# A DeltaNet scan with gate rows, k·k, k·q and inverse blocks kept or loaded, token factors folded, and a layer norm affine moved

### What does this kernel compute?

```python
# spatial gate, per 128-token chunk
v  = layernorm(gelu(zv), ln_g, ln_b)             # over the 128 of a head
y  = gelu(zu) * (einsum('hij,bnjhd->bnihd', ws, v) + bs)
# DeltaNet, per chunk and direction (g: cumulated log decay)
decay = exp(where(i >= j, g_i - g_j, -inf))
A  = where(i > j, beta_i * (k k^T) * decay, 0) + I
u, w = solve(A, [v * beta, k * beta * exp(g)])
qk = where(i >= j, (q k^T) * decay, 0)
v_new = u - w @ S
o     = (q * exp(g)) @ S + qk @ v_new
S     = S * exp(g_last) + (k * exp(g_last - g))^T @ v_new
```

### What does the change do?

- `grow` and `decay_args` on VectorE go. The log decays, already transposed in `gsT`, are stored to memory (`g_rows`) and loaded back spread over all partitions as `Gb`, 256 KB a cell. POOL adds the mask, ScalarE exponentiates with a per-token bias that holds the factor of beta and of the norm of k (`U`, `W`), and `Em` is the exponential of `Gb` itself.
- `kk` in the scan goes: the k·k of L585 is kept whole in `kkf`. `kq` runs in pair-steps 0 and 1 only and is kept in `kqf`; the later pair-steps have the same chunks with the directions exchanged.
- `transpose_blocks`, `others`, `init_blocks` and the zeroing of `Rm` go: `XiT`, the transpose of `Xi`, is written by VectorE, and both are stored into zero-filled arrays in memory (`full_r`, `full_o`, 2 MB each), in pieces of 128 bytes; whole blocks are loaded as `RO`, 1 MB a pair-step, double buffered in the second buffers of `raw` and `whi`. The zero fill is eight 512 KB stores by POOL during slots `WIN + 1` to `WIN + 4`.
- The factors of a token leave `v_evac` and `vs_step` (gone). POOL makes a scaled k for `ks_step`, ScalarE a scaled k for `s_step`.
- The layer norm's gain goes to the output of `spatial`; its offset, through four matmuls with ones (`bs_mm`), into the bias `bsb`. POOL's two passes go.
- The second buffers are taken, so slot `WOUT + 1` is loaded only when the scan no longer needs them, and the halves of slots `WOUT` and `WOUT + 1` change places.
- Lists are reordered: the square root of the norms of k before the gates' exponentials, cumulated decays before the k·k of slot 4, the gate rows' transposes within slot 5, weights' slots among the substitution rounds, `spatial` within pair-step 0.

```diff
 SP
-    xi_done -> inv_rows<-Xi -> xb (8 loads)          # after WOUT + 1
+            load(WIN + 8, ...)
+            sp.wait_ge(kkf_done, TT)
+            for b in range(NB):
+                sp.dma_start(io["kk_rows"][blk], kkf[blk, :, :, blk]...)
+            sp.wait_ge(gs_done, 1)
+            8 x sp.dma_start(gsi[own(d, b)], gsT[...])   # was on ScalarE
+            2 x sp.dma_start(io["g_rows"][d], gsT[...])
+            load(WIN + 9, ...)
+            sp.wait_ge(g_stored, 32)
+            load_gates(0)
+            load(WIN + 10), load(WIN + 11), load(WOUT)
+            sp.wait_ge(xi_done, 1)
+            sp.wait_ge(zero_stored, 8 * 16)
+            8 x sp.dma_start(io["full_r"][d, :, :, block b, block b], Xi[own(d, b)])
+            sp.wait_ge(r_stored, 8 * 16)
+            sp.wait_ge(o_stored, 8 * 16)
+            sp.wait_ge(lo_done, WOUT)
+            load_blocks(0)
+            load_gates(1)
+            sp.wait_ge(w_done, WOUT)
+            for pr in range(1, TT):
+                load_blocks(pr)                 # waits v_mm of pr - 2
+                if pr < TT - 1:
+                    load_gates(pr + 1)          # waits em_done of pr
+            (then WOUT + 1 after v_mm >= 6, WOUT + 2, WOUT + 3)
 POOL
+            decay_args(0)
+            pool.wait_ge(xi_done, 2)
+            pool.wait_ge(zero_stored, 8 * 16)
+            8 x pool.dma_start(io["full_o"][...], XiT[own(d, b)])
+            for pr in range(TT):
+                qd(pr, 0), qd(pr, 1)
+                if pr < TT - 1:
+                    decay_args(pr + 1)          # Dm = Gb + negm; waits gb_in, pm_done, nt_done
+                kd(pr, 0), kd(pr, 1)            # kd = kT * Em
 TensorE
+            pe.wait_ge(zg_done, 1)
+            t_step(0, 0), spatial(), kq(0), w_step(0), wt_step(0, 0), t_step(0, 1), wt_step(0, 1)
+            for pr in range(1, TT):
+                ks_step(sc), t_step(pr, 0), v_step(sc)
+                if pr < 2: kq(pr)
+                w_step(pr), s_step(sc), wt_step(pr, 0)
+                o_step(sc, 0), t_step(pr, 1), o_step(sc, 1), wt_step(pr, 1)
+            ks_step(3), out_part(0, 0, 1), v_step(3), out_part(0, 1, 2), o_step(3), out_part(0, 2, 4)
+            sums, out_part(1, 0, 4), rows, ...
 ScalarE
+            act.wait_ge(o_stored, 8 * 16)       # before the SiLU of zg
+            act.wait_ge(w_done, WOUT)
+            row_exps(0)
+            for pr in range(TT):
+                t_evac(pr, 0); v_evac(pr - 1); kq_evac(pr) if pr < 2
+                decay_exps(pr + 1)              # 8 ACTIVATEs of 128x128
+                t_evac(pr, 1); row_exps(pr + 1); k_scale(pr)
 VectorE
+            nt(0), center(0, 16), lo(WOUT), pair_scale(2, WIN + 11)
+            for pr in range(TT):
+                r_step(sc), p_mul(pr), x_update(pr), y_update(pr, 0)
+                gmlp_out(2), gmlp_out(3) if pr == 0 else (o_out(sc, x), s_update(sc, x)) for both x
+                nt(pr + 1), y_update(pr, 1)
+                if pr == 0: gmlp_out(0), gmlp_out(1)
+            y_lo(0), y_lo(1), r_step(3), y_lo(2), y_lo(3), o_out(3), lo(WOUT + 1)
 
-  nt:    4 stt of 128x128 from PSUM          -> one V.tensor_tensor(NTm, kkf[:, c], Dm)   128x512
-  p_mul: V.tensor_tensor(Pm, ps4(2 + x), Dm) -> V.tensor_tensor(Pm, kqf[:, c], Dm)
-  r_step: 4 stt of 128x128                   -> one V.tensor_tensor(rhs, nkv[:, c], ps4(6 + x))
```

More of the change, by code:

```diff
@@ L292, in _ @@
                 load(WIN + 10 + s, (WIN + 10 + s) % 2, wi[:, c0:c0 + 256].rearrange("(k p) n -> p k n", p=P))
-            for s in range(4):
-                load(WOUT + s, (WOUT + s) % 2, col_pair(io["w_out"][0], s))
[L295 to L303, removed]
+            load(WOUT, WOUT % 2, col_pair(io["w_out"][0], 0))
@@ L604, in _ @@
                     qkv_post(5)
+                    pe.wait_ge(gs_done, 1)
+                    for h in range(HD):
+                        last = mm(ps[:, 7, h * P:(h + 1) * P], ones[:], wsT[:, h], start=True, stop=True)
+                    last.then_inc(bs_mm, 1)
             for s in range(2):
@@ L786, in out_part @@
                     last.then_inc(w_done, 1)
-            pe.wait_ge(vn_done, 8)
-            out_part(1, 0, 4)
+            both = (0, 1)
+            pe.wait_ge(zg_done, 1)
+            for x in both:
+                t_step(0, 0, x)
+            spatial()
+            pe.wait_ge(zg_done, 2)
+            for x in both:
+                kq(0, x)
+            for x in both:
+                w_step(0, x)
+            for x in both:
+                wt_step(0, 0, x)
+            for x in both:
+                t_step(0, 1, x)
+            for x in both:
+                wt_step(0, 1, x)
+            for pr in range(1, TT):
+                sc = pr - 1
+                if pr == 1:
+                    pe.wait_ge(gm_done, 2)
+                for x in both:
+                    ks_step(sc, x)
+                for x in both:
+                    t_step(pr, 0, x)
+                for x in both:
+                    v_step(sc, x)
+                if pr < 2:
+                    for x in both:
+                        kq(pr, x)
+                for x in both:
+                    w_step(pr, x)
+                for x in both:
+                    s_step(sc, x)
+                for x in both:
+                    wt_step(pr, 0, x)
+                if pr == 1:
+                    pe.wait_ge(gm_done, 4)
+                o_step(sc, 0)
+                for x in both:
+                    t_step(pr, 1, x)
+                o_step(sc, 1)
+                for x in both:
+                    wt_step(pr, 1, x)
+            for x in both:
+                ks_step(TT - 1, x)
+            pe.wait_ge(y_upd, 4 * TT)
+            out_part(0, 0, 1)
+            for x in both:
+                v_step(TT - 1, x)
+            out_part(0, 1, 2)
+            pe.wait_ge(vn_done, 2 * TT)
+            for x in both:
+                o_step(TT - 1, x)
+            out_part(0, 2, 4)
             for h in range(HD):
@@ L1537, in y_lo @@
                 V.tensor_tensor(out=xlo[:, h, :], in0=uT[:, h, :], in1=xhi[:, h, :].bitcast(f32), op=ALU.subtract).then_inc(y_ready, 1)
-            for pr in range(TT + 1):
-                sc, iv = pr - 1, pr < TT
-                if iv:
-                    for x in both:
-                        decay_args(pr, x)
-                if sc >= 0:
+            for x in both:
+                nt(0, x)
+            center(0, 16)
+            lo(WOUT, WOUT % 2)
+            pair_scale(2, WIN + 11, pair_scaled)
@@ L1558, in _ @@
[L1558 to L1570 removed]
+                for x in both:
+                    p_mul(pr, x)
@@ L1571, in _ @@
+                for x in both:
+                    x_update(pr, x)
+                for x in both:
+                    y_update(pr, 0, x)
+                if pr == 0:
+                    gmlp_out(2)
+                    gmlp_out(3)
+                else:
                     for x in both:
                         o_out(sc, x)
-                        if sc < TT - 1:
-                            s_update(sc, x)
-                if iv:
+                        s_update(sc, x)
+                if pr < TT - 1:
@@ L1576, in _ @@
                     for x in both:
[L1577 to L1586 removed]
+                        nt(pr + 1, x)
@@ L1587, in _ @@
+                for x in both:
+                    y_update(pr, 1, x)
+                if pr == 0:
+                    gmlp_out(0)
+                    gmlp_out(1)
+            y_lo(0)
+            y_lo(1)
+            for x in both:
+                r_step(TT - 1, x)
             y_lo(2)
             y_lo(3)
+            for x in both:
+                o_out(TT - 1, x)
+            lo(WOUT + 1, (WOUT + 1) % 2)
             for h in range(HD):
```

600 lines of the change are left out of this document (275 added, 325 removed).

### What did one profiled run look like?

The page is one execution under the profiler, slowest core; times in us unless marked ns, Lnnn a source line. Parts: engine busy times, 40 slices in busy tenths (PEclk is TensorE's granted clock), DMA queues, the critical chain, the costliest instruction groups (busy, mean ns, idle before and its releaser), DMA issues.

```text
span 1161.0 us, 13390 instructions
## 1 busy us (share of the span) xinstructions
PE 1122.7 (97%) x5434; PEld 943.2 (81%) x5434; DVE 572.6 (49%) x726; ACT 380.2 (33%) x441; POOL 77.8 (7%) x87
## 2 busy tenths in 40 slices
PE   6999999999999999999789999999999999999996
PEld 5888888888888787888789987888888888888885
DVE  4335335333121776678987636543543442212866
ACT  6323223222112545533323334332232231111744
POOL 2000000000000500100411003000000000000400
PEclk8999999999999999899899989999999999999998
DMA  6332332331322322323110003223223223223211
GB/s 201 110 108 72 108 108 72 108 108 73 109 90 91 111 73 73 101 74 109 37 37 1 1 1 109 90 91 108 90 91 108 90 91 109 80 101 108 91 37 73
DMA packets 78946, 100.03 MB, mean 86 GB/s; under 512 B 6528, under 2 KB 70125, under 8 KB 78909
## 3 DMA queue, kind: packets, MB, share of 16 engines
q1 hardware_dynamic: 77485, 96.53, 25.5%
q0 software_dynamic: 1040, 2.96, 0.9%
q10 hardware_dynamic: 384, 0.03, 0.0%
HBM read 96.60 MB, written 2.88 MB: 86 GB/s over the span
## 4 chain that ended last, share of the span: by engine, by line
PE 93%; DVE 4%; ACT 2%; DMA 1%; issue 1%; SPq 0%; ACTq 0%; DVEq 0%
PE ps L422 27%; PE ps L424 27%; PE ps L423 27%; PE ps L642 5%; DMA raw<-in_ffn_w_gate 1%; DVE Rm L1456 1%; DVE wlo L1192 1%; PE ps L721 1%; PE ps L620 1%; PE ps L618 1%; PE ps L619 1%; PE ps L722 1%; PE ps L532 1%; DVE acc L1299 1%; PE ps L676 1%
## 5 line engine op out<-in xcount | busy, mean ns | idle before, releaser
L422 PE MATMUL ps<-xhi,whi 128*128 128x512 f32 x992 | 391.0, 394 | 9.1 <-DVE xlo L1215 6.1
L424 PE MATMUL ps<-xhi,wlo 128*128 128x512 f32 x992 | 388.5, 392 | 0.0
L423 PE MATMUL ps<-xlo,whi 128*128 128x512 f32 x992 | 388.5, 392 | 0.0
L881 ACT ACTIVATE whi<-raw 128x2048 fp32r<-128x2048 f32 x87 | 166.8, 1918 | 531.5 <-PE ps L424 513.0
L1192 DVE TENSOR_TENSOR wlo<-raw,whi 128x2048 fp32r<-128x2048 f32 x87 | 200.3, 2303 | 192.5 <-ACT whi L881 192.5
L422 PEld LDWEIGHTS ps<-xhi,whi 128*128 128x128 f32 x992 | 187.7, 189 | 48.6 <-DVE wlo L1192 6.6
L424 PEld LDWEIGHTS ps<-xhi,wlo 128*128 128x128 f32 x992 | 187.5, 189 | 39.7
L423 PEld LDWEIGHTS ps<-xlo,whi 128*128 128x128 f32 x992 | 187.8, 189 | 38.5
L424 PE MATMUL ps<-guhi,wlo 128*128 (+1 forms) x352 | 139.1, 395 | 0.0
L422 PE MATMUL ps<-guhi,whi 128*128 (+1 forms) x352 | 139.1, 395 | 0.0
L423 PE MATMUL ps<-gulo,whi 128*128 (+1 forms) x352 | 139.1, 395 | 0.0
(11 more groups left out here) (282 smaller groups left out, 925.4 us busy)
## 6 DMA issues: line engine op xcount, KB each, us to landing
raw<-in_ffn_w_gate SPq DMA_DIRECT2D x22, 1024.0 KB, 5.4
raw<-in_ffn_w_up SPq DMA_DIRECT2D x22, 1024.0 KB, 5.3
raw<-in_ffn_w_down SPq DMA_DIRECT2D x22, 1024.0 KB, 4.8
raw<-in_w_in SPq DMA_DIRECT2D x12, 1024.0 KB, 5.2
raw<-in_w_out SPq DMA_DIRECT2D x4, 1024.0 KB, 5.0
raw<-in_ple_gate_w SPq DMA_DIRECT2D x4, 1024.0 KB, 5.0
xtok<-in_x SPq DMA_DIRECT2D x4, 512.0 KB, 5.5
out<-otile SPq DMA_DIRECT2D x4, 512.0 KB, 2.6
```

What stands on the lines that cost most here:

```text
L422: mm(out, whi_, hi_, start=start, stop=False)
L423: mm(out, whi_, lo_, start=False, stop=False)
L424: return mm(out, wlo_, hi_, start=False, stop=stop)
L881: A(whi[p][:], raw[p][:], ACT.Copy).then_inc(hi_done, 1)
```

### How long did it take before?

| | |
|---|---|
| runs | 1161.2, 1161.83, 1161.41 us |
| the profiled execution | span 1161.0 us, 13390 instructions |
| TensorE matmul / weight load busy | 97% / 81% |
| VectorE / ScalarE / POOL busy | 49% / 33% / 7% |
| granted TensorE clock, mean | 0.98 of 2.4 GHz |

### What happened to the run time?

Faster: a run takes 3.3% less time than it did.

The kernel after takes 1123.52 us (median of four runs, 1120.03 to 1124.23), the kernel before 1161.31 us beside it: ratio 0.967, 95% interval 0.965 to 0.970. The prediction of 1127 was 3.5 us too high.

The account below looks back on a forecast made before the run. The scan was taken as bound by TensorE's own list from pair-step 1 on, by waits before. 20.5 + 15 + 3 - 2 = 36.5 us, less 2 for the port, 34.5: 1127 us, range 1118 to 1142.

Parts of the forecast that it names:

- Work off TensorE: Scan: grow, kk, transposes and two pair-steps' kq leave TensorE's list, bs_mm is added; net 20.5 us gained.
- Waits: Scan: of 18.9 us idle and half-clock time 3.9 remain, a gain of 15; bounds 5 to 18.9.
- The list of causes: Waits left in the scan: blocks from memory hidden, wt_step(0, 1) 1 us, v_step(0) 1.5 us, pair-steps 2 and 3 fit.
- The early stage: After slot 3: the square-root wait goes, about 1 us for the gates comes; gain 3 us, bounds 0 to 5.
- The tail: After the last ks_step: new waits less 1.1 us of old ones, a loss of 2 us, bounds 1 to 5.
- the two waits named there: Tail: out_part(0, 0, 1) waits 1.6 us after ks_step(3); out_part(0, 2, 4) waits 1.5 us after the last o_step.
- The port: Scan: VectorE's nt waits for POOL, 2 us a pair-step; 2 us taken off; as rival 1133 us, chance 0.22.
- The blocks late: Before the first t_step: blocks through memory come late; TensorE waits 10 to 15 us at 547, chance 0.13.
- rivals 2 and 3: Slow block stores before t_step: 1137 to 1143 us, chance 0.13; or slower than 1163.7, chance 0.03.
- No stretch outside 446 to 690 changes by more than a microsecond: Sign for the whole kernel: outside 446 to 690 us, each stretch keeps its time within a microsecond.

Follow-up runs that it names:

- e10: The kernel after with k·q computed and copied in every pair-step: 1128.58 us, 0.9733 of the kernel before.
- e11: The kernel before with k·q kept from pair-steps 0 and 1 and not computed in 2 and 3: 1160.15 us, ratio 1.001.
- e9: The kernel after with 128 bytes ahead of everything, moving operands and weights shifted together: 1119.76 us, 0.9664 of the kernel before.
- e8: The kernel after with slot 4's k·k matmuls ahead of the cumulative sums and k·k copies ahead of the gates' chain: 1118.09 us, ratio 0.9634.
- e12: The kernel after with e8's early order, gmlp_out behind the first r_step pair, POOL's qd held for nt, k·q copies ahead of vn's: 1113.04 us, 0.9610.
- e2: The kernel after with 128 unused bytes putting the down projections' operands where the kernel before has them: 1126.97 us, 0.9724 of the kernel before.
- e5: The kernel after unchanged, run again as the measure for the other runs: 1124.29 us, 0.9681 of the kernel before.
- e3: The kernel after with 128 bytes ahead of the column slots' moving operands xhi and xlo, and 128 behind: 1138.02 us, 0.980 of the kernel before.
- e4: The kernel after with 128 bytes ahead of the converted weights whi and wlo, and 128 behind: 1141.89 us, 0.985 of the kernel before.

### Why was the prediction right, point by point?

**Work off TensorE, 20.5 us: right.** From `grow` to `ks_step` the record count fell as worked out (a pair-step of 17.87 against 18.1 forecast), and e10 and e11 each show one term of it, 1.9 and 1.7 us a pair-step, for 1.8.

**Waits, 18.9 down to 3.9: mis-sized.** Of the 77.7 us in the scan 70.0 are work by the prediction's own price (625 records of 0.112), so 7.7 us are left and the gain is 11.2, not 15. The list of causes held: `wt_step(0, 1)` waits 1.11 us (1 forecast), the blocks from memory nothing. The step that failed is `v_step(0)`, priced at 1.5 us: it is 3.5, and the half clock behind it 1.6 more. I had counted `gmlp_out` ahead of `r_step` but not `nt` at 3.44 us ahead of both, nor the clock.

**The early stage, 3 us: mis-sized.** The wait of 1.83 us became 0.89, as said. But I had counted the 16 matmuls of k·k behind it nearly at full clock; they took 3.76 us, as before, and the start of the next slot was slow as before too. The gain is 1.1 us before the 0.9 of `bs_mm`. In the profile of e9, where the clock stays up behind the same wait, the way from the first sums to the scan is 3.2 us shorter: the forecast had priced that case. e8 is the 3 us that was meant, and more.

**The tail, a loss of 2: wrong, 0.2 gained.** Of the two waits named there the one before `out_part(0, 2, 4)` came, 1.5 us as said; the other is 0.15 us where 1.6 stood. And the norm's sums take 3.66 us instead of the 4.80 of before, a saving that was not counted.

**The port, 2 us taken off: right that it is there, wrong as a toll on each pair-step.** In pair-steps 2 and 3 `nt`'s pair takes 1.43 us and TensorE never waits. It is seen where POOL has two pairs of multiplies in a row, at 3.44 us, 2.2 more than in e12 (1.28), where POOL is held back. The Trainium skill (SBUF — State Buffer, "SBUF: two separate sides") says that a VectorE instruction with two inputs in SBUF and a POOL instruction that reads SBUF exclude each other at a shared port pair for a whole instruction. The two instructions of e11, which end behind POOL's two passes, agree, and so does it that the product with an input in PSUM took 0.68 beside POOL.

**The blocks late, rivals 2 and 3: false.** The first `t_step` waited for nothing. The forecast of the way there held closely: the first store is issued at 529.07 (529 forecast), the last load at 540.63, and with the 3.8 us of the rows below it lands near 544.4 (545 forecast), some 1.4 us before it is needed. The DMA issues of the kernel after (KB each, median us to landing) show the stores of 64 KB in pieces of 128 bytes landing about as fast as any other transfer:

```profile
full_r<-Xi SPq DMA_DIRECT2D x8, 64.0 KB, 2.7
full_o<-XiT POOLq DMA_DIRECT2D x8, 64.0 KB, 3.1
RO<-full_r SPq DMA_DIRECT2D x8, 256.0 KB, 3.4
RO<-full_o SPq DMA_DIRECT2D x8, 256.0 KB, 3.8
```

**Not foreseen: 6.3 us outside the scan.** "No stretch outside 446 to 690 changes by more than a microsecond" failed: the two lines differ by 2.7 and 3.6 us. The sum is 20.5 + 11.2 + 1.1 + 0.2 + 6.3 = 39.3. Without the shifted buffers the kernel would have been near the 1130 of a smaller gain (e2: 1127 on its chip, 5 us above e5). So the close hit of 1127 is partly luck, errors that cancel: the waits of the scan and the early stage were valued 5.7 us too high, the losses of the tail and of the port 4.2 us too high, and 6.3 us came from a pace that nobody had changed on purpose.

### What carries over to other kernels?

When the bound is one engine's list, count its instructions: that term held, 17.87 us a pair-step for 18.1. What goes wrong is the price of a wait, which on TensorE is the idle time plus, in most of the profiles here, a half clock of what follows, and the queue ahead of the instruction that ends it; walk through that whole queue with the measured durations. Before moving an operand of VectorE from PSUM to SBUF, look at what POOL does in that stretch. And when a change alters buffer sizes, compare the mean durations of instructions that it did not touch.

### What was not expected of the hardware?

- A float32r matmul of 128 by 512 takes 389 ns and comes every 0.227 us where weights and moving operand start at the same distance from a multiple of 256 bytes, and 394 to 397 ns where those distances differ by 128. By the ratios, against e5 on another chip, that is 14 us where three in four of the kernel's matmuls of this kind are hit (e3) and 20 us where all are (e4).
- A VectorE product of two SBUF operands took 9.16 us for two instructions beside POOL's work (e11), and 1.28 where POOL was held back (`nt` in e12).
- TensorE's clock went to its lower level (1.2 GHz; granted 0.68 in 458.2 to 465.9) behind an idle time of 0.89 us that followed 16 one-column products, and not behind the 1.11 us at 560 that followed full merge steps. In e9 the same 0.89 us had no slow clock behind them. Putting 16 ready matmuls into that wait was worth 4.3 us against e5 and 1.0 against e9.
